# A two-layer decoder trunk on eight cores: splits one per head, tanh and key factors in pieces, early loads for the second layer, residual in place

## The chip, the cores and the metric

The program runs on all eight cores of one Trainium2 chip (two dies of four cores). Every core computes the same thing for its own 64 of the 512 tokens, and reads all the weights. The metric is the device time of the slowest core, in microseconds (us).

## The reference

Everything is float32. Layer 0 is latent attention with 16 heads, layer 1 is sliding-window attention with 32 heads on a shared key and value:

```python
def mla_mixer(h, cos, sin, w_in, g_qa, w_q_up, g_kva, w_kv_up, g_qn, g_kn, w_o):
    proj = h @ w_in                       # c_q, c_kv, k_rope, gate
    q = (rms_norm(c_q, g_qa) @ w_q_up).reshape(B, S, 16, 192)
    kv = (rms_norm(c_kv, g_kva) @ w_kv_up).reshape(B, S, 16, 128 + 128)
    ...
    q, k = rope(rms_norm(q, g_qn)), rope(rms_norm(k, g_kn))
    o = dense_causal_attention(q, k, v).reshape(B, S, 2048)
    return (o * jax.nn.silu(gate)) @ w_o

x = x + mla_mixer(rms_norm(x, a_norm[0]), ...)
k_band, v_band = shared_kv(x, kv_norm, kv_w, ...)      # x @ kv_w, window of 128
x = x + swa_mixer(rms_norm(x, b_norm[0]), k_band, v_band, ...)   # x @ b_w_in, then @ b_w_o
```

## The kernel before

**Stages.** Token and latent inputs, then the query and gate products, then the keys and values of the first group of four heads, then a loop over the 16 heads (from about 262 us on), the output weights `wo` (about 388 to 469 us), and the second layer to the end. In it come the 16 units of the shared key and value weights (`kvw`), the 64 units of the input weights (`bin`) and the 32 units of the output weights (`wob`). A unit is 128 x 1024 floats, 512 KB.

**Engines.** SP issues every load. In the first layer each weight unit is *split*: ACT copies it into a rounded high part (`high_a`, helper line L647), then VectorE (DVE) subtracts that to get the low part (`low_a`, L1038). TensorE (PE) multiplies high and low parts apart. In the output weights every fourth unit from the ninth on has its low part made by POOL instead (L571). Weight units go through a ring of six slots (`raw_a`, `high_a`, `low_a`); SP may load a slot again when PE has used it (semaphore `s_used`). The second layer's weights are not split. They go through a ring of 22 slots: ten `raw_b`, and twelve `raw_c` that lie in the old slots of the first ring and come free only as the output weights end.

**Order.** Each engine runs its own program, written out by hand, and waits on semaphores. The heads go in groups of four. With h the head, PE does in an iteration: the key product of the next group (`keys`, at the third head of a group), the scores of h, the transposes of the scaled keys of h+1 when h+1 is one of a group's first two, the outputs of h-2, the value product of this group (`values`, at the group's second head), the transposes of the probabilities of h-1, and the key transposes of h+2 otherwise. In the same iteration DVE makes the maxima of the scores (L1336 and L1339), the low parts of the keys (`k_lo`, `kr_l`), reciprocals, gates, and copies of half of the transposed probabilities (L1352); ACT makes exponentials (L838) and high parts; POOL scales keys by their factors (L590, L591; the factors are one power `rk` per group, L524) and probabilities (L615). An iteration without a key or value product is called a short head below.

**Splits in the head loop.** `end_head` (L438) says up to which unit ACT and DVE have split at certain places of an iteration: after head 1 up to the 8th unit from the first of `kup` on, after head 2 up to the 10th, and so on. Units 0 and 1 are the key weights of group 0, units 2 and 3 its value weights, 4 and 5 the key weights of group 1, and so on to 15; then the output weights follow. `tokens_group` (L1795) has PE wait for both units of a product at its start. The splits come in pairs, right ahead of `keys` or `values`.

**Other places.** `gate_tanh` (L730) makes the gate's tanh in two blocks of eight tiles, the first between queries, the second ahead of the first keys. `key_factors` (L575) makes the 16 factors of a group at once. `load_plain` (L455) loads the units of the second layer, and `landed` (L1968) has PE wait for one. `outputs_b` (L2038) multiplies probabilities and values in the second layer, with 128 rows for one half of the window and 64 for the other; `keys_transposed` (L2060) does likewise.

Of the kernel before, what the change touches and what calls it, by code (L numbers as in the profile page):

```python
# [30 lines left out]
UNITS_BY_HEAD = {1: 8, 2: 10, 5: 12, 9: 14, 10: 16, 13: 18, 14: 20}  # L31
# [32 lines left out]
POOL_EVERY = 4  # L64
# [6 lines left out]
RING = RING_B + LAST_A  # L71
AHEAD = 3
# [52 lines left out]
class Plan:  # L125


    def __init__(self):
# [37 lines left out]
        self.low = [sum(self.pool_low[r] == self.pool_low[q] for q in range(r + 1)) for r in range(len(self.src))]  # L166
# [9 lines left out]
def trunk(nc, io):  # L176
    plan = Plan()
    with ExitStack() as ctx:
# [3 lines left out]
        def place(offset, *buffers):  # L182
# [58 lines left out]
            end + 12 * S, ("tmp", [P, 3, WIN], F32), ("r_q", [P, WIN], F32),  # L241
# [17 lines left out]
        x_res, x1, x1_tok, xb, x1_sq, acc_1, acc_own, kb_h, kb_l, kv_half, end = place(  # L259
            at_t, ("x_res", [P, KD, WIN], F32), ("x1", [P, KD, WIN], F32), ("x1_tok", [P, D], F32),  # L260
            ("xb", [P, KD, OWN], F32), ("x1_sq", [P, 2, WIN], F32), ("acc_1", [P, WIN], F32),
            ("acc_own", [P, 2 * OWN], F32), ("kb_h", [P, B_KV, WIN], F32R), ("kb_l", [P, B_KV, WIN], F32R),
            ("kv_half", [P, KW], F32))
        v_b, kt, kt_sq, k_dup, kp, end = place(
# [5 lines left out]
        qt, tmp_q, q_sq_b, q_st, end = place(  # L270
            at_t, ("qt", [P, QW], F32), ("tmp_q", [P, 2, S], F32), ("q_sq_b", [P, S], F32),
            ("q_st", [P, PAIRS_B, 2, OWN], F32R))
        assert end <= at_t + 2 * 4 * KD * WIN
        og_b, _ = place(at_t, ("og_b", [P, KD, OWN], F32))
        y, _ = place(at_t + 4 * (QW + 2 * S + S), ("y", [P, NB, S], F32))
# [16 lines left out]
        s_hi, s_lo, s_lo_pool, s_used = sem("s_hi"), sem("s_lo"), sem("s_lo_pool"), sem("s_used")  # L292
        s_pa, s_pd = sem("s_pa"), sem("s_pd")
        s_chain_d, s_chain_p, s_xsq = sem("s_chain_d"), sem("s_chain_p"), sem("s_xsq")
        s_gain = sem("s_gain")
# [40 lines left out]
        def low_part(r):  # L336

            return (s_lo_pool if plan.pool_low[r] else s_lo), plan.low[r]
# [34 lines left out]
        def plain(u):  # L373

            n = u % RING
# [62 lines left out]
        def end_head(h):  # L438

            return unit("kup", 0) + UNITS_BY_HEAD.get(h, 0)  # L440

# [5 lines left out]
        def _(sp):  # L447
# [7 lines left out]
            def load_plain(u):  # L455

                if u >= RING:
                    sp.wait_ge(s_used_b, u - RING + 1)
                elif u >= RING_B:
                    sp.wait_ge(s_used, used(last_a(u - RING_B)))  # L460
                elif u == 0:
                    sp.wait_ge(s_used, used(unit("vup", 2 * GROUPS_A - 1)))
                elif u == 4:
                    sp.wait_ge(s_sc, 2 * A_HEADS)
                elif u == 7:
# [1804 lines left out]
```

## Time and profile before

| what | value |
| --- | --- |
| median of 3 runs | 647.53 us (647.4 to 669.91) |
| the profiled execution | 645.98 us |
| its span, slowest core (7) | 644.1 us; cores from 633.1 (core 5) to 644.1 |
| PE busy | 612.8 us, 95% of the span, 3388 matmuls |
| DVE busy | 335.3 us, 52% |
| ACT busy | 303.7 us, 47% |
| POOL busy | 145.9 us, 23% |
| weights and inputs read | 127.65 MB, mean 199 GB/s; 336 GB/s in the second layer |

The page is of one execution on the slowest core. Busy time of PE counts matmuls whose ends are modelled, so a busy PE may still be slower than it could be. The engines of the table of stretches stand in the order PE matmul, PE weight load, DVE, ACT, POOL. The granted clock is the share of full speed that TensorE got, as a mean over a stretch. In a row of the timeline the bracket gives the idle time just before the instruction and what ended it; "x2" is two like instructions in one row.

### The profile page before, as it was taken

What the parts mean: (1) busy time and instruction counts of PE and PEld (TensorE: products, weight loads), DVE (VectorE), ACT (ScalarE), POOL (GpSimd) and SP (SyncE); (2) the same over time, 40 slices, a digit from 0 to 9 for tenths busy, and PEclk for the clock granted to TensorE, in tenths of its full rate; (3) what the DMA queues carried; (4) which work ended last, traced back from release to release, by engine and by line L of the source; (5) the groups of instructions that cost most, each with busy time, mean ns of one, the idle gap of its engine ahead of it and who ended that gap; (6) DMA issues with size and microseconds to landing.
All of it is one profiled execution on the core that took longest, in us unless ns stands there. A gap on an engine that the chain in (4) does not pass through costs nothing.

```text
span 644.1 us, 8882 instructions; the slowest of 8 cores (633.1 to 644.1 us)
## 1 busy us (share of the span) xinstructions
PE 612.8 (95%) x3388; PEld 466.4 (72%) x3388; DVE 335.3 (52%) x628; ACT 303.7 (47%) x584; POOL 145.9 (23%) x159
## 2 busy tenths in 40 slices
PE   4999999998999897999999989999999999999997
PEld 3688999998999686788887878999943233455432
DVE  4652658867788646553654664476500516631011
ACT  5646475667667536553654745476500313431000
POOL 0380100000000272640913712244510202100000
PEclk9999999999899998999999999999999999999887
DMA  8996566766567230103022067977999999999990
GB/s 258 339 278 185 165 201 192 224 199 196 143 204 207 61 107 1 66 1 107 24 66 66 1 161 264 303 268 217 264 331 335 287 281 313 339 328 327 343 320 22
DMA packets 35786, 128.76 MB, mean 200 GB/s; under 512 B 4000, under 2 KB 4256, under 8 KB 35744
## 3 DMA queue, kind: packets, MB, share of 16 engines
q1 hardware_dynamic: 35744, 128.20, 63.2%
q8 instruction: 27, 0.44, 0.3%
q14 instruction: 15, 0.12, 0.1%
HBM read 127.65 MB, written 0.52 MB: 199 GB/s over the span
## 4 chain that ended last, share of the span: by engine, by line
PE 67%; issue 11%; DVE 6%; POOL 5%; ACT 4%; DMA 4%; SPq 1%; DVEq 0%; POOLq 0%; ACTq 0%
PE bank L1632 18%; PE bank L1999 13%; PE bank L1636 9%; PE bank L1984 5%; DMA raw_a<-in_ckv 3%; PE bank L1988 3%; PE bank L1653 2%; PE bank L1655 2%; PE bank L1654 2%; PE bank L2045 2%; POOL rk L524 2%; PE bank L1901 2%; DMA raw_a<-in_wo 1%; DVE low_a L1038 1%; ACT prob L838 1%
## 5 line engine op out<-in xcount | busy, mean ns | idle before, releaser
L1038 DVE TENSOR_TENSOR low_a<-raw_a,high_a 128x1024 fp32r<-128x1024 f32 x102 | 127.6, 1277 | 59.7 <-ACT high_a L647 59.3
L647 ACT ACTIVATE high_a<-raw_a 128x1024 fp32r<-128x1024 f32 x110 | 112.7, 1053 | 35.5 <-DMA raw_a<-in_wo 22.6
L1632 PE MATMUL bank<-xq,high_a 128*128 128x384 f32 x320 | 96.4, 368 | 0.0
L1636 PE MATMUL bank<-xq,low_a 128*128 128x192 f32 x320 | 78.0, 254 | 0.0
L1632 PE MATMUL bank<-qn,high_a 128*128 128x384 f32 x256 | 74.3, 361 | 1.2 <-POOL low_a L571 1.2
L1636 PE MATMUL bank<-qn,low_a 128*128 128x192 f32 x256 | 62.1, 252 | 1.2 <-POOL qn L596 1.2
L1636 PEld LDWEIGHTS bank<-xq,low_a 128*128 128x128 f32 x320 | 61.7, 194 | 0.0
L1632 PEld LDWEIGHTS bank<-xq,high_a 128*128 128x128 f32 x320 | 60.8, 191 | 0.1
L1653 PE MATMUL bank<-high_a,c_hi 128*128 128x512 f32 x128 | 51.8, 405 | 4.1 <-DVE kr_l L1038 2.4
L1655 PE MATMUL bank<-high_a,c_lo 128*128 128x512 f32 x128 | 50.4, 394 | 0.0
L1654 PE MATMUL bank<-low_a,c_hi 128*128 128x512 f32 x128 | 50.3, 393 | 0.0
L1636 PEld LDWEIGHTS bank<-qn,low_a 128*128 128x128 f32 x256 | 48.6, 191 | 1.5 <-POOL qn L596 1.5
L1632 PEld LDWEIGHTS bank<-qn,high_a 128*128 128x128 f32 x256 | 47.4, 188 | 1.5 <-issue 1.5
L1653 PE MATMUL bank<-xk_hi,high_a 128*128 128x512 f32 x64 | 27.1, 424 | 9.9 <-DVE xk_lo L1039 9.1
L647 ACT ACTIVATE tmp<-bank 128x192 f32<-128x192 f32 x44 | 14.4, 328 | 42.3 <-PE bank L1632 42.2
L1999 PE MATMUL bank<-raw_c,xb 128*64 128x512 f32 x136 | 32.8, 607 | 0.0
L1632 PE MATMUL bank<-cq,high_a 128*128 128x384 f32 x96 | 32.3, 373 | 0.0
L838 ACT ACTIVATE prob<-prob,nmx,rq 64x384 f32<-64x384 f32 (+1 forms) x32 | 24.2, 759 | 16.4 <-DVE nmx L1339 15.9
L1653 PEld LDWEIGHTS bank<-high_a,c_hi 128*128 128x128 f32 x128 | 24.4, 191 | 9.7 <-DVE kr_l L1038 2.8
L1999 PE MATMUL bank<-raw_b,xb 128*64 128x512 f32 x120 | 28.5, 595 | 0.0
L1655 PEld LDWEIGHTS bank<-high_a,c_lo 128*128 128x128 f32 x128 | 24.3, 190 | 5.3
L1654 PEld LDWEIGHTS bank<-low_a,c_hi 128*128 128x128 f32 x128 | 24.5, 191 | 4.8
(274 smaller groups left out, 1163.0 us busy)
## 6 DMA issues: line engine op xcount, KB each, us to landing
raw_c<-in_bin SPq DMA_DIRECT2D x34, 512.0 KB, 8.6
raw_a<-in_gate SPq DMA_DIRECT2D x32, 512.0 KB, 3.6
raw_a<-in_wo SPq DMA_DIRECT2D x32, 512.0 KB, 5.3
raw_b<-in_bin SPq DMA_DIRECT2D x30, 512.0 KB, 10.7
raw_c<-in_wob SPq DMA_DIRECT2D x20, 512.0 KB, 11.8
raw_a<-in_qup SPq DMA_DIRECT2D x12, 512.0 KB, 3.7
raw_b<-in_wob SPq DMA_DIRECT2D x12, 512.0 KB, 18.2
raw_a<-in_ckv SPq DMA_DIRECT2D x10, 512.0 KB, 15.3
```

What stands on the lines that cost most here:

```text
L524: return nc.gpsimd.tensor_tensor(dst, src, minus_half[0:src.shape[0], 0:n], ALU.pow)
L647: return nc.scalar.activation(dst, src, ACT.Copy)
L838: nc.scalar.activation(prob[0:rows, h % 2, t, 0:keys], prob[0:rows, h % 2, t, 0:keys], ACT.Exp, bias=nmx[0:rows, c:c + 1], scale=rq[0:rows ...
L1038: return nc.vector.tensor_tensor(dst, src, high.bitcast(F32), ALU.subtract)
L1632: return nc.tensor.matmul(dst[:, 0:2 * WIN].rearrange("p (a w) -> p a w", a=2), w_hi[:, cols], both, start=first, stop=last)
L1636: return nc.tensor.matmul(dst[:, 0:WIN], w_lo[:, cols], highs, start=False, stop=False)
L1653: nc.tensor.matmul(dst, a_hi, b_hi, start=first, stop=False)
L1654: nc.tensor.matmul(dst, a_hi, b_lo, start=False, stop=False)
L1655: return nc.tensor.matmul(dst, a_lo, b_hi, start=False, stop=last)
L1984: nc.tensor.matmul(halo[:, :], xkv[:, k, 0:BAND], w[:, c * S:(c + 1) * S], start=k == 0, stop=k == KD - 1)
L1988: mm = nc.tensor.matmul(own[c * OWN:(c + 1) * OWN, :], xkv[:, k, BAND:WIN], w[:, c * S:(c + 1) * S], start=k < 2, stop=k >= KD - 2)
L1999: mm = nc.tensor.matmul(bank[n % 2][c * OWN:(c + 1) * OWN, :], acts[:, k, :], w[:, c * S:(c + 1) * S], start=k < 2, stop=k >= KD - 2)
```

## The change

1. The residual sum `x1` takes the place of `x_res`, which frees room for eleven more buffers of one unit each.
2. The first eleven units of the second layer go into those buffers: five are loaded ahead of the head loop (behind the first scores), six between the loads of the output weights. The ring of 22 serves the units after them. PE waits for all eleven before it uses the first.
3. ACT and DVE split one unit at the end of each of the iterations of heads 2 to 14, and three units after the loop (two before). Of the first key group's time, the fifth and sixth units are split between its key tiles.
4. Each tanh block is made in two halves; the second block's stand between the first group's key tiles.
5. The factors of a group's first head (4 columns) are made alone, those of the other three (12 columns) an iteration later.
6. All low parts of the output weights are made by DVE.
7. In the second layer `outputs_b` and `keys_transposed` use all 128 rows; the rows that were left out are zeroed by POOL in `v_b`. In `outputs_b` the loop over the halves of the window becomes the outer one.

```diff
-UNITS_BY_HEAD = {1: 8, 2: 10, 5: 12, 9: 14, 10: 16, 13: 18, 14: 20}
+FIRST_SPLIT, LAST_SPLIT = 2, 14
...
-POOL_EVERY = 4
...
+EXTRA_EARLY, EXTRA_LATE = 5, 6
+EXTRA = EXTRA_EARLY + EXTRA_LATE
...
-        self.pool_low = [r >= self.start["wo"][0] + 2 * POOL_EVERY and r % POOL_EVERY == 0
-                         for r in range(len(self.src))]
...
+        x_res, x1_tok, at_e = place(at_t, ("x_res", [P, KD, WIN], F32), ("x1_tok", [P, D], F32))
+        x1, at_e2 = x_res, at_s + 4 * KD * WIN
...
         def end_head(h):
 
-            return unit("kup", 0) + UNITS_BY_HEAD.get(h, 0)
+            return unit("kup", 0) + RING_A + max(0, min(h, LAST_SPLIT) - FIRST_SPLIT + 1)
...
+                if (name, i) == ("kup", 5):
+                    sp.wait_ge(s_sc, 1)
+                    for u in range(EXTRA_EARLY):
+                        load_plain(u)
...
+                if name == "wo" and 2 * RING_A <= i < 2 * RING_A + EXTRA_LATE:
+                    if i == 2 * RING_A:
+                        sp.wait_ge(s_pt, 2 * A_HEADS)
+                    load_plain(EXTRA_EARLY + i - 2 * RING_A)
...
                 if h % A_GRP == 0:
-                    key_factors(g)
-                    pool.wait_ge(s_rk, g + 1)
+                    key_factors(g, 0, 1)
+                    pool.wait_ge(s_rk, 2 * g + 1)
+                if h % A_GRP == 1:
+                    key_factors(g, 1, A_GRP)
+                    pool.wait_ge(s_rk, 2 * g + 2)
...
             for j in range(KD):
-                splits(end_wo(j))
                 pool.wait_ge(s_x1sq, j + 1)
...
+            link(nc.gpsimd.memset(v_b[0:OWN, 1, :], 0.0))
...
-                nc.scalar.activation(th[:, :, :], gate[:, 8 * b:8 * b + 8, :], ACT.Tanh, scale=0.5).then_inc(s_th, 1)
+                at = 8 * b + 4 * half
+                nc.scalar.activation(th[:, 4 * half:4 * half + 4, :], gate[:, at:at + 4, :], ACT.Tanh,
+                                     scale=0.5).then_inc(s_th, 1)
...
-                if j == 9:
-                    gate_tanh(0)
+                if j in (9, 10):
+                    gate_tanh(0, j - 9)
...
-            gate_tanh(1)
...
                     square(k_sq[:, :], key_bank(g, t)[:, :]).then_inc(s_kc, 1)
+                    if g == 0 and t < 2:
+                        splits(unit("kup", 0) + RING_A - 2 + t)
+                        gate_tanh(1, t)
...
             for h in range(A_HEADS):
                 g = h // A_GRP
-                if h % A_GRP == A_GRP - 2:
-                    splits(end_head(h))
-                    if g + 1 < GROUPS_A:
-                        keys(g + 1)
+                if h % A_GRP == A_GRP - 2 and g + 1 < GROUPS_A:
+                    keys(g + 1)
...
-                if h % A_GRP == 1:
-                    splits(end_head(h))
-                    if g:
-                        values(g)
+                if h % A_GRP == 1 and g:
+                    values(g)
...
                 if h + 2 < A_HEADS and (h + 2) % A_GRP >= 2:
                     keys_high(h + 2)
+                splits(end_head(h))
             splits(unit("wo", RING_A - 1) + 1)
...
+                if u < EXTRA:
+                    pe.wait_ge(s_extra, 16 * EXTRA)
+                    return plain(u)
...
-                for e in range(2):
-                    dst = bank[4 + g // 4][e * HD:(e + 1) * HD, (g % 4) * P:(g % 4 + 1) * P]
-                    for c in range(2):
-                        mm = nc.tensor.matmul(dst, v_b[c * OWN:P, c, g * HD:(g + 1) * HD],
-                                              pt_b[c * OWN:P, 2 * g:2 * g + 2, c, e * OWN:(e + 1) * OWN],
+                for c in range(2):
+                    for e in range(2):
+                        dst = bank[4 + g // 4][e * HD:(e + 1) * HD, (g % 4) * P:(g % 4 + 1) * P]
+                        mm = nc.tensor.matmul(dst, v_b[:, c, g * HD:(g + 1) * HD],
+                                              pt_b[:, 2 * g:2 * g + 2, c, e * OWN:(e + 1) * OWN],
                                               start=c == 0, stop=c == 1)
```

Three places show what moves. The first is VectorE at the turn from head 2 to head 3, before (`prob,mx` are the maxima):

```order
L1360 SCALAR_TENSOR_TENSOR of<-bank,gate 128x192 [waits s_gate,s_pv]
L1352 COPY prob_t<-bank 128x320 [waits s_pv,s_pt]
L1336 ISA prob,mx<-bank,mask_a 64x384 [waits s_pt,s_sc]
L1336 ISA mx 64x1
L1339 TENSOR_SCALAR nmx<-mx,rq 64x1 [waits s_chain_d]
L1336 ISA prob,mx<-bank,mask_a 128x512 [waits s_sc]
L1336 ISA mx 128x1
L1339 TENSOR_SCALAR nmx<-mx,rq 128x1 [waits s_chain_d]
L1038 TENSOR_TENSOR k_lo<-bank,k_hi 128x512 [waits s_kh]
L1038 TENSOR_TENSOR kr_l<-bank,kr_h 128x512 [waits s_kh]
```

and in the changed kernel:

```order
L1370 SCALAR_TENSOR_TENSOR of<-bank,gate 128x192 [waits s_gate,s_pv]
L1362 COPY prob_t<-bank 128x320 [waits s_pv,s_pt]
L1047 TENSOR_TENSOR low_a<-raw_a,high_a 128x1024 [waits s_hi]
L1346 ISA prob,mx<-bank,mask_a 64x384 [waits s_pt,s_sc]
L1346 ISA mx 64x1
L1349 TENSOR_SCALAR nmx<-mx,rq 64x1 [waits s_chain_d]
L1346 ISA prob,mx<-bank,mask_a 128x512 [waits s_sc]
L1346 ISA mx 128x1
L1349 TENSOR_SCALAR nmx<-mx,rq 128x1 [waits s_chain_d]
L1047 TENSOR_TENSOR k_lo<-bank,k_hi 128x512 [waits s_kh]
L1047 TENSOR_TENSOR kr_l<-bank,kr_h 128x512 [waits s_kh]
```

A low part now stands between the copy of the probabilities and the maxima of the next head; the line numbers are those of the changed file. The second place is VectorE at the end of head 5, ahead of the keys of group 2 (`k_ss`), before:

```order
L1360 SCALAR_TENSOR_TENSOR of<-bank,gate 128x192 [waits s_ogl,s_gate,s_pv]
L1038 TENSOR_TENSOR low_a<-raw_a,high_a 128x1024 [waits s_hi] x2
L1300 COPY v_tok<-bank 128x512 [waits s_v]
L1300 COPY v_tok<-bank 128x512 [waits s_used]
L1352 COPY prob_t<-bank 128x320 [waits s_pv,s_pt]
L1038 TENSOR_TENSOR k_lo<-bank,k_hi 128x512 [waits s_kh]
L1038 TENSOR_TENSOR kr_l<-bank,kr_h 128x512 [waits s_kh]
L1285 TENSOR_REDUCE k_ss<-k_sq 128x4 [waits s_kc] x4
```

and in the changed kernel:

```order
L1370 SCALAR_TENSOR_TENSOR of<-bank,gate 128x192 [waits s_ogl,s_gate,s_pv]
L1310 COPY v_tok<-bank 128x512 [waits s_v]
L1310 COPY v_tok<-bank 128x512 [waits s_used]
L1362 COPY prob_t<-bank 128x320 [waits s_pv,s_pt]
L1047 TENSOR_TENSOR k_lo<-bank,k_hi 128x512 [waits s_kh]
L1047 TENSOR_TENSOR kr_l<-bank,kr_h 128x512 [waits s_kh]
L1047 TENSOR_TENSOR low_a<-raw_a,high_a 128x1024 [waits s_hi]
L1291 TENSOR_REDUCE k_ss<-k_sq 128x4 [waits s_kc] x4
```

The pair ahead of the value copies is gone, and one low part, that of the second key unit of group 2, stands behind the low parts of the keys and right ahead of the sums over the new keys. The third place is SP's queue in the output weights, before:

```order
L484 DMA raw_a<-in_wo 128x1024 [waits s_used]
L468 DMA raw_b<-in_bin 128x1024
L484 DMA raw_a<-in_wo 128x1024 [waits s_used] x20
L468 DMA raw_c<-in_kvw 128x1024 [waits s_used]
```

and in the changed kernel:

```order
L492 DMA raw_a<-in_wo 128x1024 [waits s_used]
L476 DMA extra_159<-in_kvw 128x1024
L492 DMA raw_a<-in_wo 128x1024 [waits s_used]
L476 DMA extra_160<-in_bin 128x1024
L492 DMA raw_a<-in_wo 128x1024 [waits s_used]
L476 DMA extra_161<-in_kvw 128x1024
L492 DMA raw_a<-in_wo 128x1024 [waits s_used] x14
L476 DMA raw_c<-in_bin 128x1024 [waits s_used]
```

Here `extra` buffers take units of the second layer; 156 to 158 stand likewise between the loads ahead of these, and 14 loads of output weights follow in a row where there were 20.

## Rows read from the trace of the kernel before

**Rows 1.** Stretches, core 7: us, busy of each engine (instructions), granted clock, DMA, GB/s.

```profile
240.00:260.00 20.00, 16.48 (x76) 12.99 (x74) 12.14 (x25) 12.50 (x23) 4.57 (x6) 0.91 0.01 5
271.30:276.20 4.90, 4.90 (x37) 4.54 (x36) 3.80 (x13) 3.31 (x8) 4.78 (x7) 1.00 0.00 0
480.00:500.00 20.00, 20.00 (x68) 6.26 (x64) 0.81 (x2) 0.67 (x1) 0.71 (x1) 1.00 0.99 336
600.00:620.00 20.00, 20.00 (x84) 7.57 (x84) 2.75 (x4) 1.88 (x3) 0.00 (x0) 0.81 1.01 340
```

**Rows 2.** Waits of PE, core 7: waiting line, waited for: total us, times, longest.

```profile
PE bank L1851 <- POOL kr_s L591: 4.7, 4, 1.2
PE bank L1653 <- DVE kr_l L1038: 2.4, 1, 2.4
PE bank L1753 <- ACT q_g L648: 2.1, 1, 2.1
PE bank L1653 <- ACT k_sq L651: 1.7, 1, 1.7
...
PE bank L1632 <- POOL low_a L571: 1.2, 1, 1.2
...
PE bank L1653 <- DVE nmx L1339: 0.9, 1, 0.9
```

**Rows 3.** Timeline of ACT ahead of the first key tile: start us, us, engine, line.

```profile
213.75 1.49 ACT L734 ACTIVATE th<-gate 128x1536 f32<-128x1536 f32 x1
...
217.04 0.57 ACT L647 ACTIVATE k_tok<-bank 128x512 f32<-128x512 f32 x1
```

**Rows 4.** Timeline of ACT in the output weights.

```profile
403.37 1.06 ACT L647 ACTIVATE high_a<-raw_a 128x1024 fp32r<-128x1024 f32 x1 [2.25 <-DMA raw_a<-in_wo]
...
419.46 1.06 ACT L647 ACTIVATE high_a<-raw_a 128x1024 fp32r<-128x1024 f32 x1 [2.60 <-DMA raw_a<-in_wo]
```

**Rows 5.** Timeline of DVE: maxima of heads 3 and 4, a key, the tail.

```profile
266.09 0.54 DVE L1336 CUSTOM_DVE_ANT_0 prob<-bank,mask_a 64x384 f32<-64x384 f32 x1
...
271.99 0.54 DVE L1336 CUSTOM_DVE_ANT_0 prob<-bank,mask_a 64x384 f32<-64x384 f32 x1
...
274.14 0.69 DVE L1038 TENSOR_TENSOR k_lo<-bank,k_hi 128x512 fp32r<-128x512 f32 x1
...
390.21 2.36 DVE L1038 TENSOR_TENSOR low_a<-raw_a,high_a 128x1024 fp32r<-128x1024 f32 x2 [1.36 <-ACT high_a L647]
```

**Rows 6.** Timeline of ACT in the head loop.

```profile
266.08 0.47 ACT L647 ACTIVATE prob_t<-bank 128x384 f32<-128x384 f32 x1
...
292.63 0.59 ACT L647 ACTIVATE kr_h<-bank 128x512 fp32r<-128x512 f32 x1
```

**Rows 7.** Timeline of PE in the head loop: key transposes, keys of group 2.

```profile
275.71 0.60 PE L1851 MATMUL bank<-cst,k_tok 128*128 128x128 f32 x4
...
292.29 0.47 PE L1653 MATMUL bank<-high_a,c_hi 128*128 128x512 f32 x1
```

**Rows 8.** Groups of POOL by line and form: count, busy us, mean ns, idle before.

```profile
L524 POOL TENSOR_TENSOR rk<-k_mean,minus_half 128x16 f32<-128x16 f32 x4 | 11.6, 2910 | 60.7 <-DVE k_mean L1288 60.7
...
L524 POOL TENSOR_TENSOR factor<-factor,minus_half 128x4 f32<-128x4 f32 x2 | 3.0, 1478 | 21.6 <-DVE factor L1119 14.7 <-DVE factor L1136 6.9
...
L600 POOL MEMSET prob<- 64x1024 f32 x1 | 0.9, 948 | 107.3 <-DVE gate L1073 107.3
```

**Rows 9.** Timeline of SP: 20 loads of output weights.

```profile
409.45 45.99 SPq L484 DMA_DIRECT2D raw_a<-in_wo  x20
```

**Rows 10.** Timeline of PE in the output weights.

```profile
422.50 0.43 PE L1632 MATMUL bank<-qn,high_a 128*128 128x384 f32 x1
```

**Rows 11.** Timeline of PE in the second layer: outputs and transposes.

```profile
578.34 1.97 PE L2034 MATMUL bank<-cst,p_b 128*128 128x128 f32 x16 [1.10 <-DVE p_b L1518]
...
581.15 5.79 PE L2045 MATMUL bank<-pt_b,v_b 128*64 128x128 f32 x32
...
593.52 6.68 PE L2045 MATMUL bank<-pt_b,v_b 128*64 128x128 f32 x32
```

More of the change, by code:

```diff
@@ L162, in __init__ @@
             self.place[source] = u
-        self.pool_low = [r >= self.start["wo"][0] + 2 * POOL_EVERY and r % POOL_EVERY == 0
-                         for r in range(len(self.src))]
-        self.low = [sum(self.pool_low[r] == self.pool_low[q] for q in range(r + 1)) for r in range(len(self.src))]
+        self.low = [r + 1 for r in range(len(self.src))]
     def add(self, name, count):
@@ L263, in trunk @@
             ("kv_half", [P, KW], F32))
+        at_late = at_x1 + 4 * KD * WIN
+        extra = [place(at, (f"extra{n}", [P, UW], F32))[0] for n, at in enumerate(
+            (at_e, at_e + 4 * UW, at_e + 8 * UW, at_cq + 4 * 2 * KL * WIN - 4 * UW, at_e2,
+             at_late, at_late + 4 * UW, at_late + 8 * UW, at_s, at_s + 4 * UW, at_s + 8 * UW))]
         v_b, kt, kt_sq, k_dup, kp, end = place(
@@ L336, in low_part @@
         def low_part(r):
-            return (s_lo_pool if plan.pool_low[r] else s_lo), plan.low[r]
+            return s_lo, plan.low[r]
         def key_bank(g, t):
@@ L373, in plain @@
         def plain(u):
-            n = u % RING
+            if u < EXTRA:
+                return extra[u][:, :]
+            n = (u - EXTRA) % RING
             if n < RING_B:
@@ L561, in _, with key_factors @@
             factors(F_Q, 2)
-            done = [0]
-            def splits(end):
-                while done[0] < end:
-                    r = done[0]
-                    if plan.pool_low[r]:
-                        pool.wait_ge(s_hi, r + 1)
-                        nc.gpsimd.tensor_tensor(low(r), raw(r, UW), high(r).bitcast(F32),
-                                                ALU.subtract).then_inc(s_lo_pool, 1)
-                    done[0] += 1
-            def key_factors(g):
+            def key_factors(g, first, last):
                 pool.wait_ge(s_kmean, g + 1)
-                v = k_mean[:, :, :].rearrange("p t h -> p (t h)")
-                inverse_root(rk[:, g % 2, :, :].rearrange("p t h -> p (t h)"), v, TT * A_GRP).then_inc(s_rk, 1)
+                half = minus_half[:, 0:TT * (last - first)].rearrange("p (t h) -> p t h", t=TT)
+                nc.gpsimd.tensor_tensor(rk[:, g % 2, :, first:last], k_mean[:, :, first:last], half,
+                                        ALU.pow).then_inc(s_rk, 1)
             def scaled_keys(h):
@@ L824, in values @@
                     copy(v_tok[:, t, :], value_bank(g, t)[:, :]).then_inc(s_va, 1)
-            splits(unit("kup", 0) + RING_A - 1)
+            splits(unit("kup", 0) + RING_A - 3)
             act.wait_ge(s_cl, KL)
@@ L1286, in keys @@
                                             ALU.add).then_inc(s_kss, 1)
+                    if g == 0 and t < 2:
+                        splits(unit("kup", 0) + RING_A - 2 + t)
+                    if g == 0 and t == 2:
+                        gate_silu(1)
                 dve.wait_ge(s_kss, TT * g + TT)
@@ L1321, in _ @@
                                     ALU.add).then_inc(s_qsc, 1)
-            splits(unit("kup", 0) + RING_A - 1)
+            splits(unit("kup", 0) + RING_A - 3)
             keys(0)
@@ L1364, in _ @@
                 g = h // A_GRP
-                if h % A_GRP == A_GRP - 2:
-                    splits(end_head(h))
-                    if g + 1 < GROUPS_A:
-                        keys(g + 1)
+                if h % A_GRP == A_GRP - 2 and g + 1 < GROUPS_A:
+                    keys(g + 1)
                 maxima(h)
@@ L1374, in _ @@
                     gated(h - 2)
-                if h % A_GRP == 1:
-                    splits(end_head(h))
-                    if g:
-                        values(g)
+                if h % A_GRP == 1 and g:
+                    values(g)
                 if h:
@@ L1382, in _ @@
                     keys_low(h + 2)
+                splits(end_head(h))
             splits(unit("wo", RING_A - 1) + 1)
```

66 lines of the change are left out of this document (33 added, 33 removed).

## The prediction

> **What bounds the kernel now.** All rows are of core 7, the slowest, in the profiled execution: 645.98 us for the run, a span of 644.1 us inside it. The table of stretches comes first [rows 1]. In the second layer TensorE (PE) is busy 20.00 of 20 us at 480 and again at 600, while the transfers run at full share beside it (0.99 and 1.01). Both look like the limit there, so the waits have to decide: the list of what PE waited for [rows 2] has no DMA in it. PE sets the pace of the second layer, and its loads keep up. Beside the wait for the first split of the run, which nothing here touches, it is short, and lies in the first layer: four waits of up to 1.2 for the scaled keys of POOL (4.7 in all), 2.4 for the low part of the rotary keys, 2.1 for ACT's query gain, 1.7 for a key square, 1.2 for a low part that POOL makes, 0.9 for maxima. That is 13.0 us together, nearly all that a better order can win. Then one full head of the loop, 271.3 to 276.2 [rows 1]: PE is busy 4.90 of 4.90, but POOL 4.78 and VectorE (DVE) 3.80. The head loop is balanced closely: a head without key or value products lasts 4.9 us, and DVE has 1.1 us to spare in it. The last column to read is the granted clock: 0.91 in the stretch with the 2.4 us wait, 0.81 at 600.
>
> **The change, part by part.** *Tanh in halves.* One tanh takes 1.49 [rows 3]; the query gain of the first one waits behind half as much: 2.1 becomes 1.4, **-0.7**. The second tanh stands, with two high parts behind it, right ahead of the copy of the first key tile at 217.04 [rows 3]; in pieces between the key tiles it no longer holds up the squares: **-1.7** [rows 2]. *Splits of the first group.* The four units that were split in two bursts around 246 to 253 move into the heads, so the 2.4 wait for the low part goes: **-2.4** [rows 2].
>
> *One split per head, short heads.* What is taken out of the bursts comes back here. A split is a high part on ACT, 1.06 [rows 4], and a low part on DVE, two in 2.36 [rows 5], so 1.2 each. It now stands at the end of each iteration from head 2 on, ahead of the next head's maxima. At the end of head 2, ACT finishes its copy of the probabilities at 266.08+0.47 = 266.55 [rows 6]; then the high part to 267.6 and the low part to 268.8. The maxima that started at 266.09 [rows 5] start 2.7 late. One head later, DVE can absorb its spare 1.1 and gets the next split, 2.25 in a row: the maxima of 271.99 are 2.7-1.1+2.25 = 3.8 late, and with them the low part of the next keys, which ended at 274.14+0.69 = 274.83 [rows 5]. PE's key transposes at 275.71 [rows 7] wait for that, with 0.9 of slack: 2.9 lost. Some of DVE's waits in the second head are waits for ACT and may shrink again; I take 2.3. The lower bound is DVE's budget alone: 3.80+1.2 against 4.90 is 0.1 a head, 0.3 a group. The first two short heads of groups 1 to 3 repeat it: 3 x 2.3 = **+6.9** (0.9 to 8.7). After them comes the value product, in which PE has work of its own and wins nothing back.
>
> *Key factors alone.* The power over 16 columns takes 2.91, over 4 columns 1.48 [rows 8]; the first head's keys come 1.4 earlier, so the three waits of 1.2 for POOL go. This gains nothing beside the last term: the same PE instructions now wait for DVE, and the late start was counted from before's rows, which hold that wait. If DVE were not late it would be worth 3.6.
>
> *The second unit of a key group.* PE asks for both units of a product at its start. The second unit for group 2 is split at the end of head 5, for group 3 at the end of head 9, behind ACT's and DVE's work on the keys. PE was ready for the product at 292.29 [rows 7]. ACT's rotary key copy ends at 292.63+0.59 = 293.22 [rows 6]; high part to 294.3, low part to 295.5, 3.2 after 292.29. Less 0.2, as neighbouring rows overlap by 0.1: 3.0, twice, **+6.0** (between 4 and 6.4). Before, these units were split a product earlier and hidden by it.
>
> *The tail.* Before head 14, one split stands where two did, which ends the 0.9 wait for maxima [rows 2]. But a split follows head 14 (2.3 for its high and low), and after the loop three stand where two took 2.36 at 390.21, ahead of the last gates [rows 5]: 2.3-0.9+1.2 = **+2.6** (0 to 4.7, the second if the 0.9 stays and three parts run in a row).
>
> *Eleven early units.* Five load while the transfers idle (share 0.01 and 0.00 in the first two stretches of [rows 1]): nothing, and a unit in the way there would cost one transfer, 1.6. The other six go between the loads of the output weights. ACT takes up such a unit at 403.37, and the fifth after it at 419.46 [rows 4]: ten transfers (each output unit has one of the second layer behind it) in 16.1 us, 1.6 each, 3.2 a pair. PE needs one unit each 45.99/20 = 2.3 us, by the pace at which SP's loads are released [rows 9]. Each further pair falls 0.9 behind: 5.4 for six. The slack when they begin is that between the low part of the unit of 419.46 (419.46+1.06+1.2 = 421.7) and PE's start on it, 422.50 [rows 10]: 0.8. So **+4.6**. Bounds: the full six transfers, +9.6, and -1.2, if all is hidden and the wait for POOL's low part goes too, since DVE makes it now in 1.2. The gain in the second layer is nothing, since PE waits for no load there; there would be one only if PE became faster than its loads.
>
> *Outputs and keys of the second layer.* The products with v_b alternate between 128 and 64 rows; 32 of them take 5.79 and 6.68, where 16 products of one form, as short, take 1.97 [rows 11], 3.94 for 32. With all 128 rows throughout they have one form. At the rate of 1.97 the two sets would save 12.47-7.88 = 4.6; I take **-4.4**, as the change of form at each set's ends stays (0 to -4.6). The memset that zeroes the other rows is on POOL, which has 0.71 of work in 20 us in that layer [rows 1]; the one of that size in the list took 0.95 [rows 8], which is its price without that cover. The residual in place removes no instruction.
>
> On the order of the splits a rule speaks against me. The Trainium skill (Perfetto Trace Analysis, Optimizing Scalar/DVE Operations) says that where ScalarE and DVE are not saturated but cause bubbles on other engines, breaking work up may let it complete sooner. By it the spread splits would cost nothing (rival one). This trace fits its condition over the whole span, and not within a short head, where a split takes 1.2 of the 1.1 that is free.
>
> **The sum.** 645.98-0.7-1.7-2.4+6.9+6.0+2.6+4.6-4.4 = 656.9 in a run like the profiled one. The runs' median, 647.53, stands 1.5 above it, so 658.4; I say **658**.
>
> **The rivals.** *One, the splits hide.* If DVE's waits in the short heads give way and the key units come in time, the head loop loses nothing and wins the POOL waits: 645.98-0.7-1.7-2.4-3.6-4.4+4.6 = 637.8, 639 in the median; with the loads hidden as well, 633.5. For it: over 20 us at 240 DVE is busy only 12.14 and ACT 12.50 [rows 1]. Against it: program order on DVE, and unit and maxima one behind the other. Chance 0.12, in 0.06 of it faster by over 2%.
>
> *Two, half of it.* With the short heads at their budget (+0.9 for +6.9) and the two units at 4 for 6 in all, it is 658.4-6.0-2.0 = 650. Chance 0.15.
>
> *Three, slower: the stalls cost clock too.* After the 2.4 wait the granted clock was 0.91 over 20 us [rows 1], so part of the stretch ran at 1.2 instead of 2.4 GHz: 0.09 of 20, 1.8 us for one wait. The change makes two waits of 3.0 and, in the short heads, three pairs. If each of the five brings such a dip, 5 x 1.8 = 9 comes on top: 667. It decides from two dips on (658.4+3.6 = 662). Against it: the wait of 1.2 for POOL just ahead of 271.3 left its head at 1.00 [rows 1]. Chance 0.22. The Trainium skill (TensorE: Matmul & The Clock Gate, Part 1) has the clock fall back after idle time of TensorE; that the 0.91 stretch holds PE's longest wait agrees.
>
> *Four, the late stretch.* The granted clock of 0.81 at 600 [rows 1] costs 0.19 of the time it lasts: 9.5 if it holds for the last 50 us, an estimate. If the changed load pattern ended it, 658.4-9.5 = 649; nothing in the order says that it will. Chance 0.06.
>
> **How the numbers follow.** The forecast has 0.45, with its own range of 653 to 664; and a quarter of it lies above 660.5. About 2% is what a measurement of this kernel can tell from no change: 634.6 and 660.5. Slower: 0.11 of the forecast and the 0.22 of rival three, 0.33. Faster: 0.06 of rival one. Same: 0.61. The range leaves out rival one (0.12) below 645 and the last third of rival three (0.07) above 667: 645 to 667.
>
> **What would show it.** Right: the waits of 2.4 and 1.7 are gone; in the short heads PE waits for DVE at the scores and key transposes, about 1.4 each; PE waits some 3 for low_a at the start of the keys of groups 2 and 3; the heads of groups 1 to 3 take over 2 us longer; a wait for low_a or DMA in the output weights; the v_b sets take about 4 each. Wrong: PE never waits for a split in the head loop (rival one); a DMA wait in the second layer before that was hidden, or clocks below 0.95 in the head loop (rival three).

## The result, and the profile after

The changed kernel takes 666 to 670 us, against 647.5 before: the ratio is 1.032, with a 95% interval of 1.026 to 1.038. It is slower by about 20 us. 658 was forecast, with a range to 667; the direction held, and the loss was about twice as large. Where cores of a die ran at a lower clock than the rest (cores 2 and 3 at 0.94 in this profile), the other cores are read, and the kernel before has times of 640 to 642 beside those of 644 to 649, the latter where two or more cores have a mean clock of 0.98, as those with the 0.81 of [rows 1] in the last 50 us do. All rows are again of core 7 unless another is named; its span went from 644.1 to 661.3:

| stage of core 7, by PE's first instructions | before | after | change | terms on record |
| --- | --- | --- | --- | --- |
| to the second key product (`keys` of group 1) | 245.5 | 240.8 | -4.7 | -2.4 |
| from there to the first output weights | 142.4 | 166.7 | +24.3 | +10.5 |
| output weights, with the tail's waits | 81.2 | 90.2 | +9.0 | +7.2 |
| second layer | 175.1 | 163.6 | -11.5 | -4.4 |

(The -4.7 holds some 2 us of the first loads, which also differ between cores.) The sum of the right column is 10.9, of the measured one 17.2. What PE waits for, to be read beside [rows 2]: the waiting line, the releaser, total us, times, longest. Three entries of before are gone or smaller: the rotary key (2.4), the key square (1.7), the query gain (2.1 to 1.5).

```profile
PE bank L1858 <- DVE k_lo L1047: 12.2, 3, 4.1
...
PE bank L1660 <- DVE low_a L1047: 6.4, 3, 3.0
PE bank L1660 <- DVE k_lo L1047: 4.6, 3, 1.5
PE bank L1639 <- DVE x_res L1403: 4.5, 4, 1.5
PE bank L1908 <- ACT prob_t L655: 3.8, 3, 1.9
PE bank L2010 <- DMA raw_b<-in_wob: 3.1, 8, 0.7
...
PE bank L1858 <- POOL kr_s L599: 1.0, 1, 1.0
```

The waits forecast are there: 3.0 for the key units, twice, and 1.5 at the scores. But the transposes wait 4.1 for `k_lo` instead of about 1.4, in each of three groups. VectorE's timeline says why. These are the two splits ahead of it in group 1, at the ends of heads 2 and 3, each a low part of the same 128 x 1024 elements:

```profile
258.80 1.34 DVE L1047 TENSOR_TENSOR low_a<-raw_a,high_a 128x1024 fp32r<-128x1024 f32 x1 [1.36 <-ACT high_a L655]
...
265.03 4.25 DVE L1047 TENSOR_TENSOR low_a<-raw_a,high_a 128x1024 fp32r<-128x1024 f32 x1 [1.36 <-ACT high_a L655]
```

And POOL's timeline over the same time:

```profile
259.02 3.25 POOL L582 TENSOR_TENSOR rk<-k_mean,minus_half 128x12 f32<-128x12 f32 x1
...
264.39 1.25 POOL L623 TENSOR_SCALAR prob<-prob,rden 64x384 f32<-64x384 f32 x2
265.61 0.58 POOL L604 TENSOR_TENSOR qn<-of,qn 128x192 fp32r<-128x192 f32 x1
266.15 1.04 POOL L598 TENSOR_TENSOR k_tok<-k_tok,rk 128x512 f32<-128x512 f32 x1
267.16 1.04 POOL L599 TENSOR_TENSOR kr_s<-kr_tok,rk 128x512 f32<-128x512 f32 x1
```

The second low part is on the engine from 265.03 to 269.28: it ends 1.1 after POOL's last instruction (267.16+1.04 = 268.20), which is about the time it takes alone. By these times it stood still while POOL ran four instructions without a gap (the second `prob`, `qn`, `k_tok`, `kr_s`). The first pair shows the opposite order: POOL's power starts 0.2 after the low part and takes 3.25, where it takes 2.27 on average with the splits moved away (run e1 below). Of the 24 low parts at this place (three groups, eight cores) 21 took 4.25 and three 1.75. PE at the end of it, and the clock behind (the columns as in [rows 1], in the order of that table):

```profile
271.60 0.66 PE L1858 MATMUL bank<-cst,k_tok 128*128 128x128 f32 x4 [4.07 <-DVE k_lo L1047]
```

```profile
293.00:297.00 4.00, 3.91 (x11) 3.17 (x12) 0.00 (x0) 0.00 (x0) 0.00 (x0) 0.63 0.00 0
297.00:305.00 8.00, 8.00 (x37) 6.61 (x36) 2.06 (x3) 3.26 (x6) 0.00 (x0) 1.00 0.00 0
271.60:277.20 5.60, 5.60 (x25) 4.76 (x26) 4.55 (x9) 2.86 (x7) 3.82 (x5) 0.70 0.00 0
```

After the wait of 4.07 the granted clock is 0.70 until the value product, and after the wait of 3.0 that ends at 293.09 it is 0.63 for 4 us, then 1.00: part of these stretches ran at 1.2 and not 2.4 GHz. The work of 271.60 to 277.20 took 5.60; before it took 3.98 at a clock of 1.00, from the transposes at 275.71 [rows 7] to the value product at 279.69. In groups 2 and 3 the same work took 6.30 and 6.40:

```profile
325.20:331.50 6.30, 6.30 (x27) 5.54 (x27) 5.22 (x12) 2.90 (x8) 3.82 (x5) 0.61 0.00 0
379.60:386.00 6.40, 6.39 (x27) 5.58 (x27) 5.32 (x12) 3.01 (x8) 3.82 (x5) 0.60 0.01 3
```

So on core 7 each such wait brings another 1.5 (0.37 x 4) to 2.4 with it. From one value product to the next (277.2 to 331.5) a group takes 54.3, where it took 42.7: 3.0 for the key unit, 1.5+4.1-1.2 for `k_lo` in place of POOL's keys, 1.5+2.3 of clock, which is 11.2 of the 11.6. The whole stretch from the second key product to the output weights, before and after:

```profile
245.50:387.90 142.40, 134.67 (x737) 114.97 (x735) 80.44 (x200) 76.33 (x155) 58.38 (x69) 0.99 0.20 59
240.80:407.50 166.70, 143.23 (x737) 120.90 (x736) 88.53 (x192) 75.19 (x150) 61.74 (x71) 0.93 0.19 55
```

PE's idle time grew from 7.7 to 23.5, by 15.7, and its busy time, for the same 737 products, by 8.6. The waits are thus two thirds of the 24.3, and the lower clock is one third.

### The profile page after: what moved, and what is told of

Its sections match the earlier page's. It is cut to its first block, busy times and chain, and to the rows that moved or that the text cites. A ratio compares the mean times of both kernels' runs of the same rounds, so it can differ in the third digit from the quotient of the medians.

```text
span 670.7 us, 8894 instructions; the slowest of 8 cores (656.2 to 670.7 us)
## 1 busy us (share of the span) xinstructions
PE 622.5 (93%) x3388; PEld 481.6 (72%) x3388; DVE 348.1 (52%) x634; ACT 305.9 (46%) x586; POOL 142.4 (21%) x158
## 4 chain that ended last, share of the span: by engine, by line
PE 78%; DMA 7%; DVE 5%; ACT 5%; issue 3%; SPq 1%; POOL 0%; DVEq 0%; ACTq 0%
PE bank L1639 18%; PE bank L2010 10%; PE bank L1643 8%; PE bank L1660 8%; PE bank L1662 7%; PE bank L1661 7%; PE bank L1995 4%; DMA raw_c<-in_wob 3%; PE bank L1999 2%; DMA raw_a<-in_ckv 2%; ACT high_a L655 2%; PE bank L1908 2%; DMA raw_a<-in_wo 2%; DVE low_a L1047 1%; DVE prob L1346 1%
## 5 line engine op out<-in xcount | busy, mean ns | idle before, releaser
L1047 DVE TENSOR_TENSOR low_a<-raw_a,high_a 128x1024 fp32r<-128x1024 f32 x108 | 142.6, 1336 | 76.4 <-ACT high_a L655 75.7
L655 ACT ACTIVATE high_a<-raw_a 128x1024 fp32r<-128x1024 f32 x110 | 113.8, 1054 | 45.1 <-DMA raw_a<-in_wo 30.0
L1639 PE MATMUL bank<-qn,high_a 128*128 128x384 f32 x256 | 80.3, 382 | 1.7 <-DVE x_res L1403 1.7
L1643 PE MATMUL bank<-qn,low_a 128*128 128x192 f32 x256 | 64.4, 261 | 1.2 <-POOL qn L604 1.2
L1660 PE MATMUL bank<-high_a,c_hi 128*128 128x512 f32 x128 | 54.5, 425 | 5.9 <-DVE low_a L1047 5.9
L1643 PEld LDWEIGHTS bank<-qn,low_a 128*128 128x128 f32 x256 | 52.5, 206 | 1.5 <-POOL qn L604 1.5
L1661 PE MATMUL bank<-low_a,c_hi 128*128 128x512 f32 x128 | 53.4, 417 | 0.0
L1662 PE MATMUL bank<-high_a,c_lo 128*128 128x512 f32 x128 | 53.3, 417 | 0.0
L1639 PEld LDWEIGHTS bank<-qn,high_a 128*128 128x128 f32 x256 | 51.2, 203 | 2.4 <-DVE x_res L1403 2.2
L1660 PEld LDWEIGHTS bank<-high_a,c_hi 128*128 128x128 f32 x128 | 26.4, 206 | 11.6 <-DVE low_a L1047 6.4
L635 POOL TENSOR_TENSOR acc<-acc,x_sq 128x192 f32<-128x192 f32 x15 | 19.6, 1309 | 55.6 <-ACT x_sq L659 55.6
L582 POOL TENSOR_TENSOR rk<-k_mean,minus_half 128x4 f32<-128x4 f32 (+1 forms) x8 | 16.1, 2014 | 70.5 <-DVE k_mean L1298 70.5
```

Of the source, the lines that this page charges most:

```text
L582: nc.gpsimd.tensor_tensor(rk[:, g % 2, :, first:last], k_mean[:, :, first:last], half, ALU.pow).then_inc(s_rk, 1)
L635: nc.gpsimd.tensor_tensor(acc_1[:, :], acc_1[:, :], x1_sq[:, j % 2, :], ALU.add).then_inc(s_acc1, 1)
L655: return nc.scalar.activation(dst, src, ACT.Copy)
L1047: return nc.vector.tensor_tensor(dst, src, high.bitcast(F32), ALU.subtract)
L1639: return nc.tensor.matmul(dst[:, 0:2 * WIN].rearrange("p (a w) -> p a w", a=2), w_hi[:, cols], both, start=first, stop=last)
L1643: return nc.tensor.matmul(dst[:, 0:WIN], w_lo[:, cols], highs, start=False, stop=False)
```

## The experiments

Ratios are to the kernel before on the same chip. g1 and e8 ran on another chip than the other runs below, so for them stretches of the traces are read beside the times.

**e1: splits in pairs again.** In ACT's and VectorE's loops:

```diff
-FIRST_SPLIT, LAST_SPLIT = 2, 14
+UNITS_BY_HEAD = {1: 8, 2: 10, 5: 12, 9: 14, 10: 16, 13: 18, 14: 20}
...
+                if h % A_GRP == A_GRP - 2:
+                    splits(end_head(h))
...
-                splits(end_head(h))
```

> The changed kernel with one part undone: the splits stand again in pairs ahead of the key and value products, by the table of before. Theory one (a low part on VectorE is held for as long as POOL runs its key and probability instructions without a gap; in the changed kernel it took 4.25 us instead of 1.22 at the end of the last head of each group): the pairs stand where POOL has little to do, every low part of the head loop takes about 1.2 again, the waits of 4.1 and of 3.0 go, and with them the dips of the granted clock; from one value product to the next 54.3 falls to 41.5 (42.7 before, less the 1.2 wait for POOL), twice, and 4 in the first group: about 641. Theory two (the working on record: VectorE is only a little short of time in short heads): no more than the 15.5 us that the sum had for the head loop and the tail comes back: about 651. Theory three (most of the loss is the early loads'): above 660.

638.8 to 641.9, ratio 0.990 (0.986 to 0.994). Theory one holds, to 1 us: 27 us come back, where the terms on record for what was undone come to 13.1 (15.5, less the 2.4 of the rotary key, whose wait returns). No low part of the head loop is longer than 1.3; the groups take 43.1. One expectation in it fell: PE's waits for POOL's keys are still there, with the split power, and the pairs bring back the wait for the rotary key (core 0):

```profile
PE bank L1864 <- POOL kr_s L599: 5.1, 7, 1.0
...
PE bank L1666 <- DVE kr_l L1050: 2.4, 1, 2.4
```

5.1 against 4.7 [rows 2]: making a group's first factors alone only moves part of the wait from the first head's keys to the second's.

**e3: less work for POOL.** Is it POOL that holds the low part?

```diff
+                at_n, by = at + 8, by[:, :, 0:8]
-                nc.gpsimd.tensor_tensor(k_tok[:, :, at:at + NOPE], k_tok[:, :, at:at + NOPE], by, ALU.mult)
+                nc.gpsimd.tensor_tensor(k_tok[:, :, at:at_n], k_tok[:, :, at:at_n], by, ALU.mult)
```

and `kr_s` likewise.

> The changed kernel with POOL's scaling of the keys cut to 8 of 128 columns (k_tok and kr_s; the other columns keep their old values, so that part of the computation is left out). Nothing else moves. Theory one (POOL holds VectorE's low part): with two of the four instructions of POOL behind it gone, the low part at the end of a group's last head falls from 4.25 to about 2.5, the wait of 4.1 for k_lo to about 2.2, three times, and the clock dips get smaller: 658 to 662. Theory two (the low part is slow for another reason, or VectorE is short of time anyhow): the low part stays at 4.25 and the time within 2 us of 667.

Its times, 663.9 to 692.5, are no measure (in each, two or more cores ran at 0.90 to 0.95); cores 0 to 3 of its profile have spans of 648.8 to 649.8, where core 7 of the changed kernel had 661.3, a larger gain than theory one expected. The low parts answer directly. First VectorE (core 0), then POOL:

```profile
264.97 1.33 DVE L1048 TENSOR_TENSOR low_a<-raw_a,high_a 128x1024 fp32r<-128x1024 f32 x1 [1.36 <-ACT high_a L656]
```

```profile
264.22 0.59 POOL L605 TENSOR_TENSOR qn<-of,qn 128x192 fp32r<-128x192 f32 x1
264.78 0.24 POOL L599 TENSOR_TENSOR k_tok<-k_tok,rk 128x32 f32<-128x32 f32 x1
264.98 0.24 POOL L600 TENSOR_TENSOR kr_s<-kr_tok,rk 128x32 f32<-128x32 f32 x1
```

VectorE's instruction is the same, and nothing on VectorE or ACT was touched: 1.33 instead of 4.25, and 1.32 to 1.34 in all 24 cases. It fell further than to the 2.5 expected, since POOL's chain ends 0.25 after the low part starts. The waits of 3.0 for the key units and of 1.4 at the scores stay, so they do not hang on these instructions of POOL.

**g1: the key factors of a group together again.**

```diff
                 if h % A_GRP == 0:
-                    key_factors(g, 0, 1)
-                    pool.wait_ge(s_rk, 2 * g + 1)
-                if h % A_GRP == 1:
-                    key_factors(g, 1, A_GRP)
-                    pool.wait_ge(s_rk, 2 * g + 2)
+                    key_factors(g)
+                    pool.wait_ge(s_rk, g + 1)
...
```

> The changed kernel with one part undone: the key factors of a group are one power of 16 columns again. The splits stay one per head. In the run with the splits alone moved, where the factors were together, the low part at the end of a group's last head took 1.7 to 2.7 instead of 4.25, and a group took 50 to 52 instead of 54.3. Theory one, sharpened (the split power delays POOL by one held instruction, so that the low part of the next head meets POOL's four instructions in a row): low parts of 4.25 give way to 1.7 to 2.7, the waits of 4.1 for k_lo to about 2, two groups of 51 instead of 54.3 and 2 or 3 in the first: 9 less, 656 to 659 on undisturbed cores. Rival (the split of the power is neutral, as the working on record had it): low parts stay at 4.25 and the time at 666.

658.9 to 662.4, ratio 1.028 (1.021 to 1.036): some 7 us less than the changed kernel. VectorE and POOL at the same place of group 1:

```profile
266.88 1.66 DVE L1043 TENSOR_TENSOR low_a<-raw_a,high_a 128x1024 fp32r<-128x1024 f32 x1 [1.36 <-ACT high_a L651]
```

```profile
266.87 0.58 POOL L600 TENSOR_TENSOR qn<-of,qn 128x192 fp32r<-128x192 f32 x1
267.42 2.02 POOL L594 TENSOR_TENSOR k_tok<-k_tok,rk 128x512 f32<-128x512 f32 x1
269.41 1.04 POOL L595 TENSOR_TENSOR kr_s<-kr_tok,rk 128x512 f32<-128x512 f32 x1
```

Here the low part gets in after one instruction of POOL, and it is `k_tok` that takes 2.02 instead of 1.04. All 24 low parts at this place take 1.66 to 1.68. The split of the power was therefore not neutral, as the rival and the working on record had it: together with the splits it costs 7 us of the time, and more at its place. From the second key product to the output weights core 7 takes 153.4, against 166.7 in the changed kernel, with 5 us less of PE's busy time and 8 less of waits:

```profile
242.50:395.90 153.40, 138.33 (x737) 115.64 (x736) 81.13 (x192) 75.33 (x150) 63.53 (x68) 0.98 0.21 59
```

The rest of the run took part of that back (in the second layer 168.2 against 163.6). The four combinations in this stretch of core 7 show that it is the pair of changes that costs: 142.4 with neither (before), 143.7 with the split power alone (e1), 153.4 with the splits per head alone (g1; 153.6 in f3 below, without the other parts of the change), 166.7 with both.

**e2: the splits one head earlier.**

```diff
-FIRST_SPLIT, LAST_SPLIT = 2, 14
+FIRST_SPLIT, LAST_SPLIT = 1, 14
```

> The changed kernel with the one-per-head splits started one head earlier (heads 1 to 14). All theories: the second unit of the keys of groups 2 and 3 is there in time, so the two waits of 3.0 for low_a go. Theory one (low parts are held by POOL): the collision at the end of the last head of each group stays, 4.25 each and a wait of 4.1 behind it, so only 6 us and the clock of two stalls (1.5 each) come back: 657 to 661 against 667. If the lateness of a whole chain were the cause, the 4.1 waits would shrink as well: below 655.

651.7 to 653.6, ratio 1.009 (1.006 to 1.013). The waits for the key units are gone (0.4 left), and the held low parts stay (17 of 24 at this place take 4.25). That part holds. But 14 us came back, where 6 to 10 were expected. From one value product to the next, core 7 takes 48.8 instead of 54.3: 3.0 and 1.5 of that are the wait and its clock. Over the whole stretch to the output weights, the cores on which all three low parts are held give back 10: 156.6 to 157.1 (cores 0, 3 and 4), against 166.2 to 168.0 (cores 0, 4 and 7 of the changed kernel). One split fewer is left behind the loop by this edit, and the output weights are 1.4 shorter on core 7. Some 2 to 3 us of the total have no place yet. A group whose low part is not held takes 45.1 (group 3 on core 7).

**f3: the splits alone, in the kernel before.** The reverse edit of e1, in the kernel before.

> The kernel before with only the splits moved: one at the end of each of heads 2 to 14, three after the loop. The terms on record for it are +6.9, +6.0, +2.6 and -2.4, 13 in all: 660. Theory one (POOL holds low parts): the heads of a group take some 54 instead of 42.7 as in the changed kernel, 24 in all: 667 to 672, with low parts of 4.25 among them.

669.9; the spans of its cores are 650 to 658 but for core 7 (667.8, at a clock of 0.967). Core 5, at 653.9, sits 20.8 above the 633.1 of the kernel before: more than the 13 on record, less than the 24 of theory one. 12.6 of it lie between the second key product and the output weights (153.6 against 141.0), where the terms on record come to 10.5; 6.3 lie in the output weights, at a clock of 0.96. The low parts at the place take 1.7 (one of the 24 takes 2.7), not 4.25. This miss led to g1: the long hold needs the split power as well.

**e4, f1, e8: the early units.** e4 is the changed kernel with `EXTRA_EARLY, EXTRA_LATE = 5, 0`; e8 is that with the splits in pairs; f1 has the pairs and `0, 0`.

> The changed kernel without the six late early units (five stay). Theory one (in the output weights each such load costs PE 0.9, and the units loaded early are given back, since SP then waits up to 22.4 us for a slot of the ring while the transfers idle): the output weights shrink by about 5, from 90 to 85, the second layer stays as long within 2: 661 to 663. Rival (the early units do shorten the second layer, which ends on waits for its last loads): the six units come back as 6 x 1.6 = 9 us of waits there: 670 or more.

> The changed kernel with two parts undone: the splits in pairs as before, and none of the eleven units early. If the early units cost PE time in the output weights and give nothing back: 5 below the kernel with the splits alone undone (640.3), so 635. If the five that are loaded while the transfers idle do shorten the end, where PE waits for its last loads: 640 or more.

> The changed kernel with the splits in pairs as before and only the five units that are loaded while the transfers idle. Against the run with no early units at all (636.3): if those five are free, as the working on record has it, and the second layer now ends on its last loads, up to 5 x 1.6 = 8 could come off there: 628 to 632. If SP's wait for a free slot of the ring gives it back (PE uses the five first and frees no slot meanwhile): 634 to 637.

e4: 655.4 and 658.5. Its output weights take 84.6 on core 7 instead of 90.2, the second layer 164.8 instead of 163.6: theory one to a half us. The total is lower still: in its profile only 11 of the 24 low parts are held for 4.25, where it was 21, and nothing in this edit aims at that. f1: 635.4 to 637.3, ratio 0.989 (0.979 to 0.998), 4 below e1 where 5 was expected. e8: 636.5 to 641.0, ratio 0.994 (0.990 to 0.997): the five loaded while the transfers idle are no gain either. What SP waited for in the changed kernel (core 7) shows what becomes of them:

```profile
SPq L476 <- PE bank L2010: 78.5, 60, 22.4
```

The longest wait of a second-layer load for a free slot is 22.4, while PE works through the eleven units that lie outside the ring and free no slot. In that stretch the transfers stand half idle, and at the end they are the limit:

```profile
500.00:540.00 40.00, 40.00 (x136) 12.75 (x132) 6.52 (x10) 4.33 (x6) 4.27 (x5) 1.00 0.50 176
...
620.00:660.00 40.00, 33.51 (x150) 10.18 (x148) 6.84 (x10) 3.66 (x6) 0.00 (x0) 1.00 0.91 318
```

Half of 40 us is more than the 11 x 1.6 = 17.6 of transfer that was done early. The same part of the second layer has a share of 0.99 in f1, with no early unit, and of 0.85 in e8, with five (core 7):

```profile
468.00:508.00 40.00, 40.00 (x135) 12.86 (x132) 6.82 (x12) 4.33 (x6) 3.97 (x3) 1.00 0.99 322
```

```profile
470.00:510.00 40.00, 40.00 (x135) 12.95 (x136) 5.90 (x8) 4.64 (x8) 4.85 (x6) 1.00 0.85 258
```

**e6: all 128 rows, alone, in the kernel before.** The last part of the diff above with POOL's memset.

> The kernel before with one part of the change alone: outputs and key transposes of the second layer on all 128 rows (and POOL's memset). The term of the working on record: 4.4 less, 643 against 647.1. By the trace of the changed kernel, where the stretch from the first unit of the second layer to its output weights is 9.4 shorter on cores at full clock: 638. Rival (the second layer has no room before its loads, which land until 628 of 644): PE gets to the output weights 9 earlier, then waits for their loads, and no more than 5 are left: 642 or more.

638.3 to 639.7, ratio 0.994 (0.990 to 0.999). PE's part gains twice what was on record. The two sets of [rows 11] in the changed kernel:

```profile
608.46 1.92 PE L2056 MATMUL bank<-pt_b,v_b 128*64 128x128 f32 x32
...
616.52 1.97 PE L2056 MATMUL bank<-pt_b,v_b 128*64 128x128 f32 x32
```

12.47 became 3.89: 8.6, not 4.4. (32 products take what I had read for 16; the row of 16 in [rows 11] is of other products, the transposes of `p_b`.) The edit changes the rows and the order of the loops together, and which of the two gains is not shown. In e6 the stretch up to the output weights of the second layer takes 124.4 on core 7, as in the changed kernel, where it was 133.8 before on the cores at full clock. Then PE waits, which it did nowhere in [rows 2] (core 7; the second fence is the stretch from 600 on):

```profile
PE bank L2000 <- DMA raw_c<-in_wob: 4.2, 8, 1.4
```

```profile
600.00:620.00 20.00, 17.39 (x76) 4.66 (x72) 4.09 (x6) 1.78 (x3) 0.00 (x0) 1.00 1.01 337
```

Those last 32 units take 36.4 on core 7, against 28.2 before on core 5, whose clock was 1.00. So both expectations were right in part: against runs of 647 the gain is 8, against those of 640 to 642, in which the clock held, it is about 2, since the loads then end the kernel. In the kernel before, at 1.00 (core 5), the last of these loads lands at 625.8 and PE's last product on them ends at 628.9, so that only 3 us could come off; at 0.81 (core 7) the two are 629.6 and 639.9.

**f2: what gained, together.** The kernel before with tanh in halves, first-group splits between the key tiles and 128 rows.

> The kernel before with the parts of the change that gained in the trace: tanh in halves, first-group splits between key tiles, all 128 rows in the second layer, residual in place; splits in pairs, key factors together, POOL's low parts and loads as before. The stretch up to the second key product is 4.2 shorter (34.8 to 32.3 between the first two key products, and about 1.7 ahead of them), the rows give what the row experiment gives, at most 9: 634 if the loads keep up, 638 if the last loads hold PE.

637.3 to 638.2, ratio 0.991 (0.985 to 0.997): the upper of the two numbers, the last loads hold PE. It is about 1 us better than the row change alone, though the second key product comes 2 to 4 us earlier. f1 is the best of all runs, 1.1% below the kernel before: with an interval of 0.979 to 0.998 it stays open whether that is more than 2%.

## Why the prediction was wrong, point by point

**The step that failed** is the price in *One split per head, short heads*: "a low part on DVE, two in 2.36, so 1.2 each". That row was read where POOL was idle. In a short head POOL is busy 4.78 of 4.90 [rows 1], which the prediction quoted, but as a sign of balance and not as something that VectorE's instruction meets. The low part there took 4.25, the transposes waited 4.1 and not about 1.4. The place and the direction were right, the term of 2.3 a group should have been 4.4 of waits (1.5+4.1-1.2).

**Key factors alone** is the other half of that step, and it was put at nothing ("gains nothing beside the last term"). With the factors together the low part at the same place takes 1.7 (g1, f3), and the stretch to the output weights is 11.0 longer than before on core 7 in g1 and 12.6 on core 5 in f3, near the 10.5 on record. The other 13 us come with the split power (7 us of the run's time): the power of 12 columns, held 1.0 by the low part ahead of it, delays POOL's chain, and the next low part then meets all of it. That the delay is the link is read from the rows; no run moved it alone.

**The clock** (rival three, chance 0.22) came as well: 8.6 us of PE's busy time on core 7, and the sign named for it, a clock below 0.95 in the head loop, is there (0.93). The mechanism was priced at 1.8 a wait and left out of the sum, though the sum itself forecast two waits of 3.0; 3 us belonged in it for those alone. That rival three's 667 is near the measured time is luck: the waits grew by 5 more than on record as well (15.7 against 10.5), and the second layer gave 7 more than forecast.

**The second unit of a key group** was right to the tenth: 3.0, twice. *Tanh*, the key square and the rotary key were right (2.1 to 1.5, 1.7 and 2.4 gone). The waits for POOL's keys fell from 4.7 to 1.0, for the reason given: PE waits for VectorE instead.

**Tail and output weights**: 9.0 against 7.2 together. The late loads alone cost 5.6 by e4, against 4.6; the 3.4 that e4 keeps is the tail's, against 2.6.

**The second layer.** "PE sets the pace, and its loads keep up" held only as far as the list of waits went: with PE 9 us faster the loads were the bound (e6, f2), and the sign named for that, a wait for a load in the second layer, is there (3.1). The sum gave 4.4 for a change that took 8.6 from PE's work, and on core 7 11.5 came off, since 0.81 did not return there in that run (rival four, 0.06). In none of the ten profiled runs with all 128 rows is the clock of the last stretch, from the first of its 32 units on, below 0.93 on any core; in f3, without them, cores 6 and 7 have 0.81. Whether the rows ended it is not shown (in e3, which has them too, cores 4 to 7 have 0.81 from 412 to 573). So the error in the first layer was hidden in part by one of the other sign in the second.

**The rule weighed against me** (breaking work up may end bubbles) would have given 639; e1 shows that the pairs, 27 us faster, were the better order. The sentence before it on that page is the one that counted. The Trainium skill (Perfetto Trace Analysis, Optimizing Scalar/DVE Operations) says there that GpSimd and VectorE share a read port of SBUF. Its page SBUF — State Buffer (Who interferes with whom) says that a VectorE instruction with two SBUF inputs contends with a GpSimd instruction that reads SBUF, and that the second to issue blocks. The low part has two such inputs, and the trace agrees both ways (4.25 for 1.22, 3.25 for 2.27). The page speaks of one instruction holding the other; here the low part was held over four in a row in 21 of 24 cases.

## What to carry to other kernels

Before an instruction is moved, look at what the *other* engines do at its new place, not only at its own engine's spare time: here a 1.2 us subtraction went from a stretch in which POOL was nearly idle to one in which it was 98% busy, and took 4.25. Two parts that cost 1 and 11 us apart (the split power, the splits per head) can cost 24 together, so try them together and apart. Put bursts where the partner that they can collide with is idle, even if the engine itself would be more evenly loaded otherwise. And before work is taken from the engine that sets the pace, add up the transfers of the same stretch: loads that "keep up" may have only a few us to spare, and early loads help only if the queue does not idle later for want of a free slot.

## What was not expected of the hardware

A VectorE subtraction with both inputs in SBUF stood still over four instructions of POOL in a row (4.25 against 1.22), though in 3 of 24 cases at the same place it got in after the first (1.75). Instructions of VectorE with one input in a bank, as `k_lo`, were not held: 83 of the 128 in the changed kernel ran while POOL was at work, and all 128 took 0.68 or 0.69. That was read from rows, and not tried by a run of its own. After waits of TensorE of 3 to 4 us the granted clock of core 7 was 0.60 to 0.70 in the next 4 to 6 us, and back at 1.00 after that; the waits of 1.2 [rows 2] and 1.5 left no such mark. Not every such wait does: behind the two waits of 2.99 in e3 the clock fell once on core 0 and not at all on core 4. The wait of 2.4 in [rows 2] stands on all eight cores of the kernel before, and only core 7's clock fell behind it (a stretch of 142.4 against 141.0 to 141.1 on the others).
